# A hybrid decoder layer: gates finished on ScalarE by logarithm and exponential, ten late weight subtractions moved from GpSimd to VectorE

**Trace summary.** How to read it: one execution, slowest core, us unless ns; L and a number is a source line. 1 busy time by engine, 2 the same in 40 slices (tenths; PEclk the granted TensorE clock), 3 DMA queues, 4 the chain that set the end, 5 groups by cost and what they waited for, 6 DMA issues and landing times.

```text
span 938.2 us, 11727 instructions
## 1 busy us (share of the span) xinstructions
PE 877.9 (94%) x4406; PEld 513.2 (55%) x4406; DVE 468.2 (50%) x842; ACT 217.5 (23%) x345; POOL 136.6 (15%) x168
## 2 busy tenths in 40 slices
PE   2899999999989899999999999999999999898887
PEld 2666788988867576588553444344344433333333
DVE  2541555448797877733754344344434424343325
ACT  3442332335334443403110000000000000000330
POOL 1100211304233011613000000000000000000000
PEclk9999999999999999999999999999999999999999
DMA  9977765510332204452889999999999999999996
GB/s 310 352 261 247 258 224 180 195 75 13 113 108 90 90 0 176 164 232 93 355 348 413 420 421 422 421 421 421 422 421 422 422 422 421 423 421 422 422 416 271
DMA packets 67630, 275.05 MB, mean 293 GB/s; under 512 B 8756, under 2 KB 29756, under 8 KB 40452
## 3 DMA queue, kind: packets, MB, share of 16 engines
q1 hardware_dynamic: 61940, 264.41, 71.5%
q0 software_dynamic: 3952, 9.19, 2.6%
q10 hardware_dynamic: 1696, 0.87, 0.4%
HBM read 263.71 MB, written 14.70 MB: 297 GB/s over the span
## 4 chain that ended last, share of the span: by engine, by line
PE 39%; SPq 20%; DMA 3%; DVE 2%; ACT 1%; issue 1%; DVEq 0%
SPq L447 16%; PE ps L1130 12%; PE ps L731 7%; PE ps L1149 7%; PE ps L1104 4%; DMA arena<-in_w_expert_down 3%; SPq L455 3%; PE ps L938 1%; PE ps L930 1%; PE ps L1114 1%; ACT slot_r L1534 1%; PE ps L1139 1%; PE ps L894 1%; PE ps L914 1%; PE ps L1217 1%
## 5 line engine op out<-in xcount | busy, mean ns | idle before, releaser
L1130 PE MATMUL ps<-arena,hT 128*64 128x512 f32 x1024 | 229.1, 597 | 5.6 <-DMA arena<-in_w_expert_up 4.9
L1130 PEld LDWEIGHTS ps<-arena,hT 128*64 128x64 f32 x1024 | 69.8, 137 | 147.2 <-issue 132.8
L2064 DVE TENSOR_SCALAR hT<-hT 128x256 f32<-128x256 f32 x32 | 9.4, 294 | 238.6 <-ACT hT L1519 238.6
L1149 PE MATMUL ps<-arena,hT 128*64 128x512 f32 x512 | 116.9, 599 | 12.2 <-DMA arena<-in_w_expert_down 12.1
L731 PE MATMUL ps<-slot_r,xs_r 128*128 128x512 f32 x320 | 106.2, 404 | 0.8 <-issue 0.6
L731 PE MATMUL ps<-xs_r,slot_r 128*128 128x512 f32 x320 | 101.5, 398 | 4.4 <-ACT arena L1393 1.8
L731 PE MATMUL ps<-slot_r,hT_r 128*128 128x512 f32 x224 | 88.1, 394 | 0.0
L731 PEld LDWEIGHTS ps<-slot_r,xs_r 128*128 128x128 f32 x320 | 77.4, 262 | 11.1 <-issue 2.9
L1149 PEld LDWEIGHTS ps<-arena,hT 128*64 128x64 f32 x512 | 34.1, 137 | 73.9 <-issue 58.6
L731 PEld LDWEIGHTS ps<-xs_r,slot_r 128*128 128x128 f32 x320 | 58.1, 188 | 19.9 <-issue 3.3
L1515 ACT ACTIVATE hT<-ps,slot_rstd 128x512 f32<-128x512 f32 x32 | 22.0, 687 | 200.8 <-PE ps L1104 200.8
(11 more groups left out here) (304 smaller groups left out, 1087.3 us busy)
## 6 DMA issues: line engine op xcount, KB each, us to landing
arena<-in_w_expert_gate SPq DMA_DIRECT2D x64, 1024.0 KB, 24.7
arena<-in_w_expert_up SPq DMA_DIRECT2D x64, 1024.0 KB, 26.8
arena<-in_w_expert_down SPq DMA_DIRECT2D x32, 2048.0 KB, 29.4
xn<-in_w_ada SPq DMA_DIRECT2D x16, 1024.0 KB, 4.9
arena<-in_w_in SPq DMA_DIRECT2D x12, 1024.0 KB, 8.1
arena<-in_w_ada SPq DMA_DIRECT2D x8, 1024.0 KB, 12.2
arena<-in_w_branch_gate SPq DMA_DIRECT2D x4, 2048.0 KB, 8.5
xs<-in_x SPq DMA_DIRECT2D x8, 512.0 KB, 8.1
```

What stands on the lines that cost most here:

```text
L1130: mm = pe.matmul(ps[64 * h:64 * h + 64, 2, :], xeT[:, xb, k, CAP * j:CAP * (j + 1)], w_gu(b)[:, :, k, 256 * h:256 * h + 256], start=(k == ...
L1149: mm = pe.matmul(ps[64 * h:64 * h + 64, 4, :], hhT[:, f % 2, 64 * (f // 2):64 * (f // 2) + 64], w_dn(b)[:, f, h * CH:(h + 1) * CH], start= ...
```

**Old kernel.**

| | before |
|---|---|
| median of three runs | 943.56 us |
| the profiled execution, its own time | 940.12 us |
| its span in the trace | 938.2 us |
| TensorE busy (PE) | 877.9 us, 94% |
| VectorE busy (DVE) | 468.2 us, 50% |
| ScalarE busy (ACT) | 217.5 us, 23% |
| GpSimd busy (POOL) | 136.6 us, 15% |
| PE, DVE, ACT, POOL busy in 240 to 280 us | 35.74, 33.69, 15.45, 11.93 us |
| the same in 280 to 320 us | 35.67, 32.45, 16.52, 9.31 us |
| the same in 320 to 360 us | 39.79, 31.62, 16.43, 4.56 us |
| transfers in 500 to 900 us | 422 GB/s |

**Reference program.**

```python
h = rms_norm(x, g_norm_mix[l]) * (1 + scale1) + shift1
proj = h @ w_in[l]
...
o_dil = dilated_attention(qa, ka, va)          # 4 heads x 3 patterns, combined by softmax denominators
o_sb = stick_breaking_attention(qb, kb, vb)    # 4 heads, suffix sums of log(1 - sigmoid(z))
g_dil, g_sb = jnp.split(jax.nn.sigmoid(h @ w_branch_gate[l]), 2, axis=-1)
merged = g_dil * (o_dil @ w_branch_dil[l]) + g_sb * (o_sb @ w_branch_sb[l])
x = x + gate1 * (merged @ w_out[l])
h2 = rms_norm(x, g_norm_ffn[l]) * (1 + scale2) + shift2
y = hierarchical_moe(h2, ...)                  # 32 experts, two per token
x = x + gate2 * y
```

**Patch.** Adding 1 and the reciprocal become ln(1 + e) and exp(-that), two instructions of ScalarE, placed at the end of each attention step, after the first split, and in the loop over the heads. The ten subtractions of chunks 7 to 11 become VectorE instructions (`late_lo`) at the places where VectorE had finished gates, and in the output product. On TensorE the score product of head 0 (`sb_z(0)`) moves ahead of the last value product and a transposition. The third bias load is issued by SyncE instead of ScalarE.

```diff
@@ GpSimd
-            def split_lo(j, half):
-                pool.wait_ge(whi_ok, 2 * j + half + 1)
-                pool.tensor_tensor(w_half(w_lo(j), j, half), w_half(w_raw(j), j, half),
-                                   w_half(w_hi(j), j, half).bitcast(F32), ALU.subtract).then_inc(wlo_pool, 1)
...
-                if r < 2:
-                    split_lo(7, r)
...
-                if i in (1, 2):
-                    split_lo(8, i - 1)
-            for j in (9, 10):
-                for half in range(2):
-                    split_lo(j, half)
...
-            for half in range(2):
-                split_lo(11, half)
@@ TensorE
             gate(8)
+            sb_z(0)
             values(2 * NT - 1)
             out_transposes(2)
-            sb_z(0)
             gate(9)
@@ ScalarE
+            def gate_finish(f):
+                act.wait_ge(gate_exp, f + 1)
+                link(act.activation(gT[:, f, :], gT[:, f, :], ACT.Ln, bias=1.0))
+                act.activation(gT[:, f, :], gT[:, f, :], ACT.Exp, scale=-1.0).then_inc(gate_ok, 1)
...
                 if s >= NT + 1:
                     mix_exp(s - NT - 1)
+                gate_finish(s)
...
             gate_exp_(9)
             split_sp(0)
+            gate_finish(8)
+            gate_finish(9)
...
                     split_sp(h + 1)
+                    gate_finish(10 + 2 * h)
...
                     gate_exp_(11 + 2 * h)
+                    gate_finish(11 + 2 * h)
@@ VectorE
+            def late_lo(j, half):
+                dve.wait_ge(whi_ok, 2 * j + half + 1)
+                dve.tensor_tensor(w_half(w_lo(j), j, half), w_half(w_raw(j), j, half),
+                                  w_half(w_hi(j), j, half).bitcast(F32), ALU.subtract).then_inc(wlo_late, 1)
...
-            def gate_finish(f):
-                dve.wait_ge(gate_exp, f + 1)
-                link(dve.tensor_scalar(gT[:, f, :], gT[:, f, :], 1.0, None, ALU.add))
-                dve.reciprocal(gT[:, f, :], gT[:, f, :]).then_inc(gate_ok, 1)
...
-                if s < 2 * NT - 1:
-                    gate_finish(s)
+                if s % NT in (1, 2):
+                    late_lo(7 + s // NT, s % NT - 1)
...
             out_T(3)
-            gate_finish(2 * NT - 1)
             for h in range(NH):
                 sb_args(h)
-                for f in (8, 9):
-                    gate_finish(2 * h + f)
+                if h == 0:
+                    late_lo(9, 0)
+                    late_lo(9, 1)
...
+                if h in (1, 2):
+                    late_lo(10, h - 1)
...
+                if u in (0, 1):
+                    late_lo(11, u)
```

More of the change, by code:

```diff
@@ L280, in hybrid_layer @@
         h_full, hi_ok, lo_ok = sem("h_full"), sem("hi_ok"), sem("lo_ok")
-        whi_ok, wlo_ok, wlo_pool = sem("whi_ok"), sem("wlo_ok"), sem("wlo_pool")
+        whi_ok, wlo_ok, wlo_late = sem("whi_ok"), sem("wlo_ok"), sem("wlo_late")
         m_full, mhi_ok, mlo_ok = sem("m_full"), sem("mhi_ok"), sem("mlo_ok")
@@ L383, in more_rounds, with load_bias @@
             return top
+        def load_bias(eng, r):
+            for j in range(4):
+                lo = 2048 * r + CH * j
+                eng.dma_start(modr[32 * j:32 * j + 32, :],
+                              b_ada[0:1, lo:lo + CH].to_broadcast([32, CH])).then_inc(bias_in, 16)
         @block.sync
@@ L415, in _ @@
                 sp.dma_start(ada_slot, ada_rows[:, n % KC, lo:lo + 2048]).then_inc(ada2_in, 16)
+                if n == KC + 3:
+                    sp.wait_ge(mod_out, 16)
+                    sp.wait_ge(gates_kept, 1)
+                    load_bias(sp, 2)
                 if n in (1, 2):
@@ L792, in gate @@
                     else:
-                        pe.wait_ge(wlo_pool, 2 * (j - 7) + 2)
+                        pe.wait_ge(wlo_late, 2 * (j - 7) + 2)
                 if f > 10:
@@ L1023, in _ @@
                     pe.wait_ge(whi_ok, 2 * (10 + j) + 2)
-                    pe.wait_ge(wlo_pool, 2 * (10 + j - 7) + 2)
+                    pe.wait_ge(wlo_late, 2 * (10 + j - 7) + 2)
                 if u >= 2:
@@ L1276, in _ @@
             act.dma_start(c_in[:], c[0].rearrange("(p k) -> p k", k=KC)).then_inc(c_ld, 16)
[L1277 to L1281, removed]
             for g in range(4):
@@ L1349, in _ @@
             act.wait_ge(first_T, 5)
-            load_bias(1)
+            load_bias(act, 1)
             def store_qk(u):
@@ L1381, in _ @@
                     seed(st[:, 32:40], st[:, 40:48], var_ok, 1 + m + 1, seed_ok)
[L1382 to L1385, removed]
                 if t in (1, 2):
```

**Outcome.** New time over old: 0.9912, so faster.

The changed kernel takes 936.07 us (median of five runs, 931.92 to 938.63) against 942.84 us for the kernel before, measured beside it (five runs, 941.53 to 945.4). The ratio is 0.9912, 95% interval 0.9887 to 0.9937: 0.88% faster, about 8.3 us (5.9 to 10.7); the two medians by themselves lie 6.8 us apart. The profiled execution took 931.92 us with a span of 930.1 us; before it was 940.12 and 938.2 us.

What follows compares the result with a forecast made beforehand. The prediction took TensorE to set the pace in 200 to 400 us, so only its idle time counted. Waits of 3.4 + 1.8 + 0.7 less 0.4 us gave 5.5 us gained: 938.1 us, range 935 to 941.8 us.

Steps and rivals of the forecast that it cites:

- TensorE sets the pace here, so only its waits count: In 200 to 400 us TensorE is nearly always busy; its idle time counts, not the 60 us of VectorE work removed.
- The first wait: TensorE's 4.3 us wait for the softmax exponentials of two attention steps; 0.9 us was expected to remain, so 3.4 gained.
- The two waits of head 0: TensorE's waits of 1.8 us for a gate exponential and 0.7 us for the stick-breaking weights' exponential; both were to go.
- the sum: Total gain over TensorE's three waits: 3.4 + 1.8 + 0.7, less some 0.4, makes 5.5 us, passed on to the end.
- new small waits: Deduction of some 0.4 us from the expected gain, for small waits newly arising on TensorE.
- The way to a slower kernel: ScalarE's added 1.3 us on TensorE's path in all eight attention steps: 10 us come, 6 go, about 948 us; slower: 0.05.

**Why the prediction was right in kind and too small in size.**

**The main cause.** The kernel is faster because no subtraction runs on GpSimd any more beside VectorE's urgent small instructions, while the gates' move to ScalarE gives VectorE room for these subtractions. In the profiled pair this is worth 7.5 us between the first gate product and the second output product, 4.1 in the attention steps and 3.4 in the first two heads. While such a subtraction (4.6 us) ran, VectorE's scaling of four columns took 3.53 us instead of 0.17 and ended with it; the softmax exponentials and TensorE's transpositions waited behind it, 4.3 us in two steps, of which 0.5 are left. With only the two subtractions of chunk 8 put back on GpSimd the scaling took 3.53 us again and the kernel 943.36 us, as much as before (ratio 0.9993, interval 0.9976 to 1.0010), where the changed kernel has 0.9912; in its trace 3.3 us of the time lost against the changed kernel are the longer wait and 5.8 us a fall of TensorE's clock behind it. With the gates on ScalarE and all ten subtractions on GpSimd it took 945.73 us, 0.25% more than before.

**Which instructions are held.** Beside a GpSimd subtraction the scaling of four columns and, with all subtractions on GpSimd, the masked adds with two SBUF inputs (4.41 and 4.53 us instead of 0.56 and 0.29) ended with that subtraction; a reduction (1.22 us) and a subtraction with one input from PSUM (1.49 us) kept their time. The Trainium skill, "SBUF — State Buffer", section "Who interferes with whom", says that VectorE and GpSimd share a pair of ports, and that a VectorE instruction in a two-port mode, or with two SBUF inputs against a GpSimd instruction that reads SBUF, contends with GpSimd: whichever comes first keeps the pair for its whole length, and the other blocks fully. The traces agree with it in these rows; that the scaling is in a two-port mode no row shows.

**"TensorE sets the pace here, so only its waits count": right.** VectorE lost 47 us of busy time and the kernel some 8 us. From the fourteenth gate product to the second output product, where TensorE has one wait of 0.7 us in either kernel, they need 61.06 and 61.05 us.

**"The first wait goes because the scaling is no longer held": right.** 4.3 us of waiting became 0.5. The prediction left 0.9 us for ScalarE's added instructions; they took 0.62 and 0.63 us, as estimated, and stand between the exponential of the mix (255.58 us) and the softmax (256.88 us), as foreseen.

**"The two waits of head 0 go because the add and reciprocal of gate 7 no longer stand in front": right in effect, half right in cause.** Both waits, 0.7 and 1.8 us, are gone. In the kernel before the timeline (start, duration) reads:

```profile
296.50 9.31 POOL L596 TENSOR_TENSOR slot_r<-arena,slot_r 128x2048 fp32r<-128x2048 f32 x2 [21.57 <-ACT slot_r L1327]
296.72 4.62 DVE L1800 TENSOR_SCALAR arena<-arena 128x512 f32<-128x512 f32 x1
301.37 3.35 DVE L1801 RECIPROCAL arena<-arena 128x512 f32<-128x512 f32 x1
304.64 1.43 DVE L1853 TENSOR_TENSOR xn<-xn,ps 128x1280 f32<-128x1280 f32 x1
```

The add took 4.62 us instead of 0.42, the reciprocal 3.35, and only then came the arguments of head 0. But the reciprocal was the smaller part: with the gates still on VectorE and the subtractions moved there, add and reciprocal stood at the same place, the arguments started 5.8 us behind the suffix sums (296.62 and 302.39 us) instead of 10.0 (294.66 and 304.64), and both waits were gone. And with the gates on ScalarE but the subtractions on GpSimd the first of them came back, 2.14 us instead of 0.7, since now the masked adds were held.

**What the gates' move is for.** It doesn't shorten TensorE's path by itself; it makes room. With the subtractions on VectorE and the gates left there too, the kernel took 944.55 us (ratio 1.0012, interval 0.9996 to 1.0028): the hold was gone, but a reciprocal of 3.35 us and a subtraction of 2.23 us stood in line, and TensorE waited 3.4 us for the low part of gate 8's weights, 2.1 us before the transpositions of the last attention step and 1.7 us at head 1. That is 7.2 us of new waits for 7.0 us of old ones; TensorE's clock also fell there, to 0.65 and 0.71 behind two of its waits. Neither half of the change gains; together they gain 0.88%.

**The step that failed is the sum.** The gain was put at 5.5 us: 3.4 for the first wait, 1.8 and 0.7 for the others, less 0.4 for new small waits. The trace has 7.5 us between the first gate product and the second output product, and the whole kernel gained 8.3 us by the ratio (5.9 to 10.7), although its median of 936.07 us lies in the expected range of 935 to 941.8 us. Five things make up the 2.0 us between 5.5 and 7.5:

- The first wait left 0.5 us and not 0.9; the way to the transpositions of the last attention step became 3.9 us shorter where 3.4 were counted.
- The 0.4 us of new waits did not come.
- 0.7 us at head 1 were put at nothing, since most of it is in no list of waits. Before, TensorE began the low parts of that head's suffix sums at 321.70 us, when VectorE's split (320.15 us plus 1.49) had just ended, and the sums themselves were listed as waiting 0.17 us. From the twelfth gate product to the score product behind these sums it was 10.78 us (312.56 to 323.34) and is 10.09 us (304.72 to 314.81).
- The two waits of head 0, counted at 2.5 us, gave 2.7. A listed wait counts from the modelled end of the product before, and a product that doesn't wait starts ahead of that end (0.39 us long, 0.23 us after one another), so a wait that goes is worth a little more than its figure: at the second transposition it was 1.77 us for a listed 1.60.
- Between the transpositions of the last step and the suffix sums of head 0 it was 20.7 us and is 20.5 us. The cause of these 0.2 us is open; it is not the moved score product, with which put back it is 20.5 us too.

The profiled executions differ by another 1.0 us ahead of the first gate product, which no term of the sum covered. The four traces with the third bias load on SyncE begin that product at 199.78 to 200.41 us, the two with it on ScalarE at 200.85 and 202.06 us; whether that is the load's doing, these few traces don't show.

**The way to a slower kernel did not come about.** ScalarE's 1.25 us per gate came on TensorE's path in one attention step of eight, with the 0.5 us that are left. One step of it does come about when the hold stays: with all subtractions on GpSimd the gate's two instructions stand behind the held scaling and the softmax behind them, and the wait grew from 2.65 to 3.83 us.

**What the gain of the whole run owes to the clock is open.** The profiled runs of the kernel before and of the changed kernel show a clock of 1.00 in all stretches of these stages, so in the pair of profiles the clock has no part in the 8.2 us (940.12 to 931.92). With chunk 8 alone on GpSimd, a wait of 3.8 us cost another 5.8 us of half clock, and the other kernels with one half of the change lost time to the clock as well, so their times say more against them than their waits do. The four other runs of the changed kernel, 933.48 to 938.63 us, have a mean clock of 0.993 to 0.996 where the profiled one has 0.999, and 25 other runs of the kernel before 0.987 to 0.999; where it fell in them is not known.

**What to carry to other kernels.**

Before work is put on GpSimd because that engine is idle, look at what VectorE does beside it: here a GpSimd instruction of 4.6 us stretched small VectorE scalings and adds of the critical chain to its own end, and in a profile this shows as a four-column operation of several microseconds that ends together with a GpSimd row. When such work moves to VectorE, first make room in its queue, else the wait only changes its name. Sum the gain by distances between the same two products in the two traces: here they gave 7.5 us where the listed waits had shrunk by 6.4. And look at the granted clock before a difference is put down to waits.

**What the runs showed of the hardware.**

- Not every VectorE instruction between SBUF and SBUF is held, as was supposed before the experiments: the reciprocal of 128x512 took its 3.35 us beside the second half of GpSimd's 9.31 us, and the reduction of 128x1024 its 1.22 us. Held were the scalings and the additions of a constant (0.17 to 3.53 us, 0.42 to 4.62 us) and the adds with two SBUF inputs.
- Two GpSimd subtractions in a row leave a gap that a held VectorE instruction gets: the first masked add ended with the first half of chunk 9 and the second waited for the second half.
- TensorE's clock fell to 1.2 GHz behind a wait of 3.84 us and was back at 2.4 GHz only in the stretch from 276 us, with TensorE at work again since 263.33 us; behind the waits of 2.65 and 1.60 us in the profiled kernel before it stayed at 2.4 GHz. Behind the same wait of 1.8 us before the suffix sums of head 0 it fell in three of six profiled runs (stretches of 4 us with 0.58, 0.61 and 0.71) and stayed at 1.00 in the other three.
- The same subtraction of 128x2048 takes 4.63 us on GpSimd and 2.28 us on VectorE.
